# One reordering of the stage between projections and output projection: weight splits, casts, divisions, taps and a mean change places

## What was changed

Six edits, all in the stage up to the output projection:

1. VectorE subtracts panel 2 (whole, as the fifth of `FIRST_PARTS`), GpSimd begins with panel 3. SP and PE wait for panel 2 on VectorE's semaphore.
2. PE does 20 taps of block 3 instead of 22 (its second portion has 8), VectorE 11 instead of 9.
3. On ScalarE the casts of panels 17 and 18 go: 17 behind `take_mixed(2)`, and 18 behind the squares, ahead of 19.
4. On GpSimd the last sums of `conv_sum` go ahead of the subtraction of panel 17.
5. On PE attention block 0 of the output projection goes ahead of `conv_mean`.
6. On VectorE divisions go ahead of sums of sink and shift: `divide(0, 0)` ahead of `sunk(1)`, `divide(1, 1)` ahead of `sunk(2)`; the first of the rest taps moves from ahead of the third query's rotation to later.

```diff
-TAPS_BEFORE = (4, 10, 2, 2, 2, 2)
+TAPS_BEFORE = (4, 8, 2, 2, 2, 2)
...
-CONV_SUM_BEHIND = 17
+CONV_SUM_BEHIND = 16
...
-FIRST_PARTS = ((0, 0), (1, 0), (0, 1), (1, 1))
+FIRST_PARTS = ((0, 0), (1, 0), (0, 1), (1, 1), (2, 0))
+FIRST_SPLIT = 3
 def split_after(n):
-    return n - HALVED + 1
+    return n - FIRST_SPLIT + 1
...
             def low_part(n, c):
-                pool.wait_ge(w_hi_done, len(FIRST_PARTS) + n - HALVED + 1)
-                if n == HALVED:
-                    pool.wait_ge(x_lo_done, len(PIECES))
+                pool.wait_ge(w_hi_done, len(FIRST_PARTS) + n - FIRST_SPLIT + 1)
...
-            for n in range(HALVED, PANELS):
+            for n in range(FIRST_SPLIT, PANELS):
...
             def weights(e):
                 panel = PANEL_OF[NUM[e]]
-                pe.wait_ge(w_lo_done, split_after(panel))
+                if panel < FIRST_SPLIT:
+                    pe.wait_ge(first_lo_done, FIRST_PARTS.index((panel, 0)) + 1)
+                else:
+                    pe.wait_ge(w_lo_done, split_after(panel))
...
             mixed(2)
+            out_half(("att", 0))
             conv_mean()
-            for m in range(2):
-                out_half(("att", m))
+            out_half(("att", 1))
             pe.wait_ge(conv_sq_summed, 1)
...
             exps(2, 0)
-            casts_behind(("q", 1))
             take_mixed(0)
...
             take_mixed(2)
-            casts_behind(("q", 2))
+            casts_behind(("q", 1))
             load_functions(ACT.Sqrt)
...
             x_low(3, PIECES[3])
+            first_low(4)
...
-            rest_taps(1)
             rotate_q(2)
...
             maxima(1)
+            divide(0, 0)
             sunk(1)
-            divide(0, 0)
             divide(0, 1)
             maxima(2)
             divide(1, 0)
+            rest_taps(1)
+            divide(1, 1)
             sunk(2)
             rest_taps(1)
-            divide(1, 1)
-            rest_taps(1)
             divide(2, 0)
-            rest_taps(CONV_K - POOL_TAPS - 9)
+            rest_taps(CONV_K - POOL_TAPS - 8)
```

More of the change, by code:

```diff
@@ L447, in _ @@
                 if n >= RS:
-                    if n - RS < HALVED:
-                        sp.wait_ge(first_lo_done, FIRST_PARTS.index((n - RS, 1)) + 1)
+                    if n - RS < FIRST_SPLIT:
+                        sp.wait_ge(first_lo_done, FIRST_PARTS.index((n - RS, len(panel_parts(n - RS)) - 1)) + 1)
                     else:
```

## The program it belongs to

```python
proj = x @ w_in                        # q, k, v, and u for the convolution
attn = sliding-window attention of q, k, v with sinks: p / (sum(p) + exp(s - m))
c_in = u[..., :CONV_WIDTH] * sigmoid(u[..., CONV_WIDTH:])
c = depthwise_conv(c_in, 31 taps) + bias
c = silu(layer_norm(c))
mix = concat([attn, c]) @ w_out
h = layer_norm(ALPHA * x + mix)
up = h @ w_up ; depthwise conv of 3 taps ; f = (silu(a) * b) @ w_down
ple = sigmoid(h @ w_pg + b_pg) * (p @ w_pe)
y = layer_norm(ALPHA * h + f + ple)
```

## The kernel as it stood

| | us |
|---|---|
| times of 3 runs | 348.43, 350.0, 362.35 |
| their median | 350.0 |
| the profiled execution | 348.37 |
| its span, slowest of 8 cores | 346.3 |
| spans of the 8 cores | 344.1 to 346.3 |

### Its profile

The page is one execution under the profiler, slowest core; times in us unless marked ns, Lnnn a source line. Parts: engine busy times, 40 slices in busy tenths (PEclk is TensorE's granted clock), DMA queues, the critical chain, the costliest instruction groups (busy, mean ns, idle before and its releaser), DMA issues.

```text
span 346.3 us, 6677 instructions; the slowest of 8 cores (344.1 to 346.3 us)
## 1 busy us (share of the span) xinstructions
PE 328.2 (95%) x2588; PEld 321.7 (93%) x2588; DVE 210.7 (61%) x480; ACT 202.0 (58%) x362; POOL 262.6 (76%) x157
## 2 busy tenths in 40 slices
PE   8889999996999999999999999999999999999980
PEld 7789999875999999999999999999999999999970
DVE  1679999875566948686687777775485201111066
ACT  3645775478747976766576776766664243345043
POOL 1097999998288858897798999898887888988003
PEclk9999999998999999999999999999999999999996
DMA  6958685025436437675656666656656556654003
GB/s 161 295 191 251 173 301 160 3 64 179 123 96 197 139 118 203 215 189 184 193 169 197 207 204 194 191 195 193 186 167 187 161 172 179 201 186 129 0 0 124
DMA packets 19166, 57.81 MB, mean 167 GB/s; under 512 B 3008, under 2 KB 4544, under 8 KB 19136
## 3 DMA queue, kind: packets, MB, share of 16 engines
q1 hardware_dynamic: 19136, 57.40, 54.6%
HBM read 55.77 MB, written 1.72 MB: 166 GB/s over the span
## 4 chain that ended last, share of the span: by engine, by line
PE 72%; POOL 12%; issue 6%; DMA 5%; DVE 3%; SPq 1%; ACT 1%; DVEq 0%; POOLq 0%; ACTq 0%
PE ps L579 23%; PE ps L580 23%; PE ps L581 23%; POOL w_lo L481 7%; DMA w_raw<-in_panels 5%; POOL pacc L563 2%; POOL smp_prod L525 1%; DVE res L1571 1%; POOL smp_prod L516 1%; ACT w_hi L898 1%; SPq L436 1%; SPq L393 1%; DVE h_raw L1332 1%; POOL x_lo L554 1%; DVE ps L1297 1%
## 5 line engine op out<-in xcount | busy, mean ns | idle before, releaser
L481 POOL TENSOR_TENSOR w_lo<-w_raw,w_hi 128x1024 fp32r<-128x1024 f32 (+1 forms) x98 | 230.7, 2366 | 60.4 <-ACT w_hi L898 59.2
L898 ACT CAST w_hi<-w_raw 128x1024 fp32r<-128x1024 f32 (+2 forms) x102 | 103.2, 1015 | 80.4 <-DMA w_raw<-in_panels 64.8
L579 PE MATMUL ps<-h_hi,w_hi 128*128 128x264 f32 (+1 forms) x416 | 118.0, 284 | 0.0
L581 PE MATMUL ps<-h_hi,w_lo 128*128 128x264 f32 (+1 forms) x416 | 117.9, 283 | 0.0
L580 PE MATMUL ps<-h_lo,w_hi 128*128 128x264 f32 (+1 forms) x416 | 117.8, 283 | 0.0
L580 PEld LDWEIGHTS ps<-h_lo,w_hi 128*128 128x128 f32 x416 | 78.5, 189 | 0.0
L579 PEld LDWEIGHTS ps<-h_hi,w_hi 128*128 128x128 f32 x416 | 78.3, 188 | 0.0
L581 PEld LDWEIGHTS ps<-h_hi,w_lo 128*128 128x128 f32 x416 | 78.0, 188 | 0.0
L579 PE MATMUL ps<-f_hi,w_hi 128*128 128x262 f32 x176 | 50.4, 287 | 0.0
L581 PE MATMUL ps<-f_hi,w_lo 128*128 128x262 f32 x176 | 50.0, 284 | 0.0
L580 PE MATMUL ps<-f_lo,w_hi 128*128 128x262 f32 x176 | 49.9, 284 | 0.0
(11 more groups left out here) (201 smaller groups left out, 517.7 us busy)
## 6 DMA issues: line engine op xcount, KB each, us to landing
w_raw<-in_panels SPq DMA_DIRECT2D x90, 512.0 KB, 4.4
w_raw<-in_panels SPq DMA_DIRECT2D x8, 384.0 KB, 4.2
x_raw<-in_x SPq DMA_DIRECT2D x4, 320.0 KB, 7.9
out_y<-res SPq DMA_DIRECT2D x4, 262.0 KB, 2.5
w_raw<-in_panels SPq DMA_DIRECT2D x4, 256.0 KB, 7.9
diag<-in_diag SPq DMA_DIRECT2D x2, 512.0 KB, 7.1
x_far<-in_x_far SPq DMA_DIRECT2D x1, 384.0 KB, 4.6
diag_more<-in_diag SPq DMA_DIRECT2D x1, 384.0 KB, 4.8
```

The lines of the kernel that those rows point to most:

```text
L481: pool.tensor_tensor(w_lo[:, n % WS, c], w_raw[:, n % RS, c], w_hi[:, n % WS, c].bitcast(F32), ALU.subtract).then_inc(w_lo_done, 1)
L579: pe.matmul(out, w_hi[:, sl, c], hi, start=first, stop=False)
L581: return pe.matmul(out, w_lo[:, sl, c], hi, start=False, stop=last)
L898: act.copy(w_hi[:, n % WS, c], w_raw[:, n % RS, c]).then_inc(w_hi_done, 1)
```

## Timing with the edit

Run time went down by 0.93%.

The changed kernel takes 345.18 us as the median of 6 runs, the kernel before beside it 349.25 us. One of the six before, at 362.35 us, is a slow run, and the ratio is taken from the fast ones alone: 0.9907, with a 95% interval of 0.9879 to 0.9936, about 0.9% faster, within 2%. The forecast was 346.8 us, in a range of 344.8 to 350.0. The drop was forecast at 1.6 us and came out at 3.3 (profiled executions: 348.37 to 345.03).

The account below looks back on a forecast made before the run. PE was taken as the bound, busy 95% of 346.3 us, with 4.4 us of waits in this stage. Core 6 was to win 3.3 us, core 2 1.05; 1.6 was taken: 348.4 - 1.6 = 346.8 us, range 344.8 to 350.0.

Parts of the forecast that it names:

- Panel 2 on VectorE: Start, PE's wait for GpSimd's split of panel 2: gain between nothing and 1.1 us, 1.1 taken; nothing lost at panel 3.
- The start of the scores: Scores on PE: 0.7 us sooner, 1.1 from panel 2 less 0.43 for VectorE's added tap work.
- Two taps and divisions: Scores to last turns: 0.9 us from two taps fewer on PE, about 0.15 from the first division running earlier.
- Panel 17's cast: ScalarE ahead of the mixed values: without the cast `mixed(1)` starts at 76.75 instead of 79.97 us, attention block 0 at 79.85.
- the sum and the mean: GpSimd's convolution sum ends 2.36 us sooner, at 81.15; PE's mean starts at 81.4 us without a wait, instead of 83.58.
- the wait that takes its place: PE waits about 1.6 us in front of the variance, which on core 6 comes at 85.05 instead of 88.61 us.
- Two casts behind the squares: ScalarE ahead of the root: a second cast delays the root by 0 to 1.0 us; 0.25 taken as lost.
- From core 6 to the slowest: Whole span: core 6 wins 3.3 us, core 2 1.05, the slowest core 1.25 by arithmetic; 1.6 taken.
- All of it arrives: Rival: the slowest core is one like core 6, the whole 3.3 us shows, time 345.1 us; chance 0.15.
- The clock: Core 6's half clock goes, 1.34 us; rival, chance 0.15: it falls again behind PE's two 1.5 us gaps, 349.8 us.
- ACT sets the divisions: Rival: ScalarE's exponentials set the divisions, turns gain 0.7 instead of 1.75 us, core 2 nothing: 348.4 us; chance 0.15.

Follow-up runs that it names:

- s2: Changed kernel with edit 1 undone (GpSimd splits panel 2 again): 346.46 us, ratio 0.996 to the kernel before.
- s1: The changed kernel measured again, nothing altered, as yardstick for the other runs: 345.44 us, ratio 0.9921 to the kernel before.
- s7: Changed kernel with edit 2 undone (22 taps of block 3 on PE, ten behind the scores): 345.50 us, ratio 0.990 to the kernel before.
- s5: Changed kernel with the order of edit 6 undone (sums of sink and shift ahead of the divisions again): ratio 0.994 to the kernel before.
- s4: Changed kernel with edit 5 undone (mean of the convolution ahead of attention block 0): 344.93 us, ratio 0.992 to the kernel before.
- s6: Changed kernel with edit 4 undone (last convolution sums behind panel 17's subtraction on GpSimd): 348.93 us, ratio 1.0016 to the kernel before.
- s9: Kernel before with edit 3 alone (panel 17 cast behind the last mixed values, 18 behind the squares): ratio 1.011 to the kernel before.
- s8: Changed kernel with the mean ahead of attention block 0 and GpSimd's state work behind panel 18 instead of 16, some casts later: 346.14 us.
- s12: Against s8: panel 19 cast directly behind the root, the cast of `p_raw` in its place, state work behind panel 22: 344.79 us, ratio 0.9881 to the kernel before.

## Afterwards

### Why the prediction was right, and where not

- **Panel 2 on VectorE** was right in the main: PE's wait of 1.1 us for GpSimd is gone, undoing the edit costs 0.94 (s2), and the split took 1.23 us against 1.29. That PE would start the panel as it comes to it is 0.4 us off on core 6. That nothing would be lost at panel 3 holds on core 6; core 4 lost 0.6 us there, and in s1 four cores lose 0.5 to 1.1 us.
- **The start of the scores** was to come 0.7 us sooner, 1.1 less 0.43. It came 1.07 sooner on the mean, 1.22 on core 2 and 1.75 on core 6. The 0.43 was too much: PE's wait for VectorE's last query grew from 0.30 to 0.57 us. What core 6 has beyond the mean goes with the start of the program and is luck: PE's waits there for `x_lo`, the low half of the input, were 1.6 us before and 0.3 after, and by core they were anything from nothing to 1.6 us before. Two waits of core 6 before:

```profile
PE ps L579 <- DVE x_lo L1293: 1.6, 3, 0.7
...
PE ps L658 <- DVE q L1235: 0.3, 1, 0.3
```

- **Two taps and divisions** were right in their sum and wrong in the shares. Scores to turns was to lose 1.05 us (0.9 and 0.15) and lost 1.06. But undoing the taps alone gives back 0.51 and undoing the divisions alone gives back all of it. The two bounds lay almost at one time: after, the eight taps end at 68.62 us (64.87 + 3.75) and the division at 68.66 (67.97 + 0.69). So the divisions alone move the turn by 0.55 us (13.87 to 13.32, s7), the taps alone by nothing (13.87, s5), both together by 1.06. As the taps also delay the scores by 0.7 us on VectorE, edit 2 is worth nothing by itself, where the prediction's 0.9 less 0.43 gave it half a microsecond.
- **Panel 17's cast, the sum and the mean, the wait that takes its place** were right, counted from the turns: block 0 3.95 us behind them forecast, 4.0 measured; the mean 5.5 and 5.55; the variance 9.15 and 9.13; the new wait 1.6 and 1.5 us.
- **Two casts behind the squares** were put at 0.25 us. The table has both sides: variance to last matmul is 247.39 us before (334.10 - 86.71) and 247.45 after (331.40 - 83.95). The cost is under 0.1 us.
- **From core 6 to the slowest** is the step that failed; it is the term that was mis-sized, 1.6 us where 3.3 were measured. I let core 2, at 346.1 us, decide the end, with a gain of 1.05 us. But that span was long because of what comes behind PE: its last matmul started at 333.61 us, 12.5 us before its span's end, while core 6's started at 335.94, 10.4 us before. After, these are 331.69 and 331.39. The part behind PE is 10.3 to 12.6 us by core before and 10.4 to 11.9 after, and no edit touches it. What the edits can move is PE's end, and there the cores gained 1.68 to 4.55 us, 2.70 on the mean. I should have ranked the cores by their last matmul: core 6 was the last by 1.1 us (335.94 against 334.83 on core 4), and it gained the 4.55. Core 2's own sum was short as well: its variance came 1.86 us sooner (84.23 against 86.09) and not 1.3, as its scores gained 1.22 us and not 0.7.
- **All of it arrives** names the time that was measured, but in part by luck. It wanted a slowest core like core 6, with a gain of 3.3 us. Core 6 gained 4.55 us at its last matmul. The slowest core after is core 0, which gained 1.68 there and had one of the shortest spans before (344.3 us).
- **The clock.** That the fall would go was right on core 6 and more general than I said: five of the eight cores fell before, none in the profile after or in that of s1. The rival did not happen there, with gaps of 1.46 and 1.52 us. (In the execution of 347.43 us the mean clock of core 5 was 0.984; whether it fell there is not in a trace.) Falls came behind waits of 2.08 us in s4, 2.4 us in s6 and 5.5 us in s9, and the one in s4 cost 1.0 to 1.3 us. The Trainium skill (page "TensorE: Matmul & The Clock Gate", section "HAM oscillation — how this bites in real kernels") tells of a kernel in which PE waits for a transfer between bursts of matmuls and each burst begins at the lower clock. The 5.5 us waits of s9 agree with it, as the clock fell behind them on all eight cores.
- **ACT sets the divisions** falls with s5. (Its time should have been 348.2 us and not 348.4: core 2's span of 346.1 and the 2.07 us around it.)

What stays open: the runs do not settle why a wait of 2.37 us left one core of s6 at full clock and took down the other seven, or why, before, core 2 kept its clock behind 2.46 us and core 4 lost it behind 2.33.

### What to carry to other kernels

Rank the cores by the end of the work that the change touches, not by their spans, when something random follows it. Edits that stand on two sides of one wait have no price of their own: here one alone cost 1.1%, another alone gained 0.5%, and the smaller portion of taps moved the turns only beside the divisions, so undo them one by one and also try them one by one. And a gain at one stage has to be followed until the end of the program: in s8 a gain of 2 us was lost 24 us later, at a wait that had been 0.2 us.

### What was not expected of the hardware

In s12 the first `cnv_lo` on VectorE took 2.35 us instead of 0.43, on every core alike. The view of that line (duration in ns: least, median, most; first and last start) on core 2:

```profile
L1464 DVE TENSOR_TENSOR cnv_lo<-cnv_raw,mix_hi x4: 420/420/2349, 86.9 to 89.8; 128x264 fp32r<-128x264 f32 x4
```

It ended at 89.21 us (86.86 + 2.35), and GpSimd's third subtraction in a row, which ran when it began, ended at 88.91 (81.82 + 7.09): 0.3 us before it. In the changed kernel GpSimd was done at 88.69 us on core 6, 0.27 us before the first `cnv_lo`, and all four took 0.43; in s8 small state work ran there instead, and the first took 0.59. The Trainium skill (page "SBUF — State Buffer", section "🔬 SBUF: two separate sides") says that VectorE and GpSimd share a pair of ports, that an instruction of GpSimd, or one of VectorE with two inputs in SBUF, whichever starts first, holds it until it is done, and that the other waits. `cnv_lo` has two such inputs, and the trace agrees: 0.43 + 1.9 us. The profile of the changed kernel has a second case that agrees, a tiny addition on VectorE of two tensors in SBUF (L1369), here on core 6:

```profile
L1369 DVE TENSOR_TENSOR u_out<-u_out,u_add x22: 163/1199/1833, 127.4 to 243.1; 128x4 f32<-128x4 f32 x22
```

Of the 176 of these on the eight cores, 30 began with no subtraction of GpSimd beside them, or in the last 0.1 us of one, and took 0.163 to 0.165 us. The other 146 began earlier in one, took up to 1.86 us, and each ended 0.016 to 0.030 us behind the end of that subtraction. A version of s12 with the state work back in its place was not run. It is also a second reason to look at what a late engine meets when an order is changed: s12 lost here half of what it had won.
